# Attention loop of a hybrid block: logits moved behind the values, fill pieces regrouped

**Trace summary.** How to read it: one execution, slowest core, us unless ns; L and a number is a source line. 1 busy time by engine, 2 the same in 40 slices (tenths; PEclk the granted TensorE clock), 3 DMA queues, 4 the chain that set the end, 5 groups by cost and what they waited for, 6 DMA issues and landing times.

```text
span 793.1 us, 9542 instructions
## 1 busy us (share of the span) xinstructions
PE 778.2 (98%) x3851; PEld 639.7 (81%) x3851; DVE 373.1 (47%) x576; ACT 254.6 (32%) x421; POOL 25.4 (3%) x45
## 2 busy tenths in 40 slices
PE   6999999999999999999999999999999999999996
PEld 6988888788666688888889888888888888888885
DVE  4688434356877444252446443343344444223224
ACT  6444221244455232322333322232233233123111
POOL 5000000012100000000000000000000000000000
PEclk9999999999999999999999999999999999999999
DMA  7434333211111035322421333233333223322302
GB/s 228 126 100 141 124 107 106 58 50 54 54 54 47 8 107 192 104 76 105 140 73 54 107 107 90 73 103 107 106 107 106 69 91 109 124 87 74 139 0 107
DMA packets 61916, 75.64 MB, mean 95 GB/s; under 512 B 3680, under 2 KB 49840, under 8 KB 61872
## 3 DMA queue, kind: packets, MB, share of 16 engines
q1 hardware_dynamic: 61872, 75.02, 29.5%
HBM read 72.92 MB, written 2.10 MB: 95 GB/s over the span
## 4 chain that ended last, share of the span: by engine, by line
PE 71%; issue 1%; DVE 0%; ACT 0%; POOLq 0%; POOL 0%; DVEq 0%; ACTq 0%
PE bank L1146 22%; PE bank L1148 22%; PE bank L1147 22%; PE bank L1367 1%; PE bank L1335 1%; PE bank L1352 1%; PE bank L1158 0%; PE bank L1342 0%; PE bank L1339 0%; ACT square_out L449 0%; DVE probs L978 0%; ACT x L684 0%; DVE yfT_lo L955 0%; DVE work L873 0%; DVE x L1118 0%
## 5 line engine op out<-in xcount | busy, mean ns | idle before, releaser
L1146 PE MATMUL bank<-hT_hi,w_hi 128*128 128x512 f32 (+1 forms) x680 | 261.2, 384 | 2.1 <-DVE hT_lo L709 2.1
L1148 PE MATMUL bank<-hT_hi,w_lo 128*128 128x512 f32 (+1 forms) x680 | 257.2, 378 | 0.0
L1147 PE MATMUL bank<-hT_lo,w_hi 128*128 128x512 f32 (+1 forms) x680 | 257.0, 378 | 0.0
L725 DVE TENSOR_TENSOR w_lo<-stage,w_hi 128x1024 fp32r<-128x1024 f32 x125 | 152.4, 1223 | 221.8 <-ACT w_hi L469 213.2
L469 ACT ACTIVATE w_hi<-stage 128x1024 fp32r<-128x1024 f32 x127 | 133.4, 1053 | 132.0 <-PE bank L1148 127.4
L1146 PEld LDWEIGHTS bank<-hT_hi,w_hi 128*128 128x128 f32 x680 | 128.8, 189 | 26.1 <-POOL w_lo L412 2.3
L1148 PEld LDWEIGHTS bank<-hT_hi,w_lo 128*128 128x128 f32 x680 | 128.7, 189 | 23.8
L1147 PEld LDWEIGHTS bank<-hT_lo,w_hi 128*128 128x128 f32 x680 | 128.8, 189 | 21.7
L1146 PE MATMUL bank<-w_hi,aT_hi 128*128 128x512 f32 x176 | 68.5, 389 | 0.0
L1147 PE MATMUL bank<-w_lo,aT_hi 128*128 128x512 f32 x176 | 68.5, 389 | 0.0
L1148 PE MATMUL bank<-w_hi,aT_lo 128*128 128x512 f32 x176 | 68.5, 389 | 0.0
(11 more groups left out here) (175 smaller groups left out, 765.3 us busy)
## 6 DMA issues: line engine op xcount, KB each, us to landing
stage<-in_w_in SPq DMA_DIRECT2D x21, 1024.0 KB, 5.2
stage<-in_w_gate SPq DMA_DIRECT2D x11, 1024.0 KB, 5.3
stage<-in_w_up SPq DMA_DIRECT2D x11, 1024.0 KB, 5.3
stage<-in_w_down SPq DMA_DIRECT2D x22, 512.0 KB, 4.4
stage<-in_w_out SPq DMA_DIRECT2D x4, 1024.0 KB, 5.0
x_nat<-in_x SPq DMA_DIRECT2D x4, 512.0 KB, 5.7
stage<-in_w_br_mlstm SPq DMA_DIRECT2D x4, 512.0 KB, 3.5
stage<-in_w_br_fox SPq DMA_DIRECT2D x4, 512.0 KB, 4.6
```

The lines of the kernel that those rows point to most:

```text
L725: dve.tensor_tensor(ring(w_lo, g), staged(g), ring(w_hi, g).bitcast(F32), ALU.subtract).then_inc(lo_split, 1)
L1146: pe.matmul(o, a_hi, b_hi, start=first, stop=False)
L1147: pe.matmul(o, a_hi, b_lo, start=False, stop=False)
L1148: return pe.matmul(o, a_lo, b_hi, start=False, stop=last)
```

**Timings so far.**

| | before |
|---|---|
| time, median of 3 runs | 794.84 us |
| the profiled execution, its own time | 794.99 us |
| span in its trace | 793.1 us |
| TensorE matmuls busy | 778.2 us (98%) |
| VectorE busy | 373.1 us (47%) |
| ScalarE busy | 254.6 us (32%) |
| granted TensorE clock, mean | 0.996 |

**Reference program.**

```python
# z = rmsnorm(x) @ w_in + b_in, split into the parts below; SEQ = 512, D_MODEL = 1024
y_m = rmsnorm_per_head(mlstm(mq, mk, mv, mi, mf)) * mlstm_norm_g * sigmoid(mo)
...
for blk in range(s // Q_BLOCK):                      # Q_BLOCK = 128, eight heads of 64
    logits = (jnp.einsum("bhtd,bhsd->bhts", q[:, :, lo:hi], k[:, :, :hi]) * scale
              + (cum[:, :, lo:hi, None] - cum[:, :, None, :hi]))
    p = jax.nn.softmax(jnp.where(mask, logits, -jnp.inf), axis=-1)
    outs.append(jnp.einsum("bhts,bhsd->bhtd", p, v[:, :, :hi]))
...
mix = jax.nn.sigmoid(gm) * (y_m @ w_br_mlstm[l]) + jax.nn.sigmoid(gf) * (y_f @ w_br_fox[l])
x = x + mix @ w_out[l]
x = x + swiglu(rmsnorm(x, norm2_g[l]), w_gate[l], w_up[l], w_down[l])
```

**Patch.** In pair v's turn TensorE did: transposes of v, logits of v+2, one piece of fill (two in the first pairs), values of v, one piece or none. It now does: transposes of v, two pieces, values of v, logits of v+2. Eight new pieces, the two mLSTM products of the first mixing step, follow the 32 gate pieces: four pieces run ahead of the loop, 32 in it, four behind it. The banks of the mixing step change, and the fourth gate's tanh moves into the loop.

```diff
--- before.py
+++ after.py
@@ -1041,9 +1041,9 @@
                             dve.wait_ge(fox_pv, FOX_PAIRS)
                         s = mix_sum[b % 2]
 
-                        dve.scalar_tensor_tensor(out=s[:, :], in0=work[2 + j][:, :], scalar=1.0, in1=psum[2 * j][:, :],
+                        dve.scalar_tensor_tensor(out=s[:, :], in0=work[2 + j][:, :], scalar=1.0, in1=psum[YM_BANKS[j]][:, :],
                                                  op0=ALU.add, op1=ALU.mult).then_inc(mix_step, 1)
-                        dve.scalar_tensor_tensor(out=work[0][:, :], in0=work[4 + j][:, :], scalar=1.0, in1=psum[2 * j + 1][:, :],
+                        dve.scalar_tensor_tensor(out=work[0][:, :], in0=work[4 + j][:, :], scalar=1.0, in1=psum[YF_BANKS[j]][:, :],
                                                  op0=ALU.add, op1=ALU.mult).then_inc(mix_step, 1)
                         dve.wait_ge(mix_step, 3 * b + 2)
                         dve.tensor_tensor(s[:, :], s[:, :], work[0][:, :], ALU.add).then_inc(mix_step, 1)
@@ -1405,38 +1405,54 @@
                 if k == KD - 1:
                     last.then_inc(used, 1)
 
-            pieces = iter(range(4 * KD))
-            gate_piece(next(pieces))
+            def ym_branch_piece(i):
+
+                j, k = i // KB, i % KB
+                g = G_BR + 4 + j
+                if i == 0:
+                    pe.wait_ge(ymT_lo_ready, H_M)
+                if k == 0:
+                    pe.wait_ge(lo_split, g + 1)
+                    take(YM_BANKS[j], (mix_step, 3 * j + 1))
+                three(psum[YM_BANKS[j]][:, :], ring(w_hi, g)[:, k, :], ring(w_lo, g)[:, k, :], ymT_hi[:, k, :],
+                      ymT_lo[:, k, :], k == 0, k == KB - 1)
+
+            def fill(i):
+                if i < 4 * KD:
+                    gate_piece(i)
+                else:
+                    ym_branch_piece(i - 4 * KD)
+
+            pieces = iter(range(4 * KD + 2 * KB))
+            fill(next(pieces))
             mlstm_transpose(2)
-            gate_piece(next(pieces))
-            gate_piece(next(pieces))
+            for _ in range(3):
+                fill(next(pieces))
             for v in range(FOX_PAIRS):
                 fox_transpose(v)
+                if v == 0:
+                    mlstm_transpose(3)
+                fill(next(pieces))
+                fill(next(pieces))
+                fox_values(v)
                 if v + 2 < FOX_PAIRS:
                     fox_logits(v + 2)
-                if v == 0:
-                    mlstm_transpose(3)
-                for _ in range(FILL_BEFORE[v]):
-                    gate_piece(next(pieces))
-                fox_values(v)
-                for _ in range(FILL_AFTER[v]):
-                    gate_piece(next(pieces))
-            assert next(pieces, None) is None
+            for i in pieces:
+                fill(i)
 
 
             for c in range(4):
                 for n in range(4):
                     if c:
                         z_columns(G_BR + 6 * c + n, GATE_BANKS[n], (gate_tanh, 4 * c + n + 1))
-                if c == 0:
-                    pe.wait_ge(ymT_lo_ready, H_M)
                 for j in range(2):
                     g, b = G_BR + 6 * c + 4 + j, 2 * c + j
-                    pe.wait_ge(lo_split, g + 1)
-                    columns(g, 2 * j, (mix_step, 3 * b + 1), ymT_hi, ymT_lo, 0, KB, False)
+                    if c:
+                        pe.wait_ge(lo_split, g + 1)
+                        columns(g, YM_BANKS[j], (mix_step, 3 * b + 1), ymT_hi, ymT_lo, 0, KB, False)
                     if b == 0:
                         pe.wait_ge(yfT_lo_ready, KB)
-                    columns(g, 2 * j + 1, (mix_step, 3 * b + 2), yfT_hi, yfT_lo, KB, KB)
+                    columns(g, YF_BANKS[j], (mix_step, 3 * b + 2), yfT_hi, yfT_lo, KB, KB)
 
 
             for r in range(ROWS):
@@ -1510,10 +1526,9 @@
 N_FIRST = 3
 FOX_Y = 0
 SPLIT_AT = (1, 2, 6, 10)
-TANH_AT = (2, 6, 11)
-FILL_BEFORE = (2, 2) + (1,) * 14
-FILL_AFTER = (1, 0, 1, 1, 1, 1, 1, 1, 1, 0, 0, 1, 1, 1, 0, 0)
-GATE_BANKS = (6, 4, 5, 7)
+TANH_AT = (2, 6, 10, 14)
+GATE_BANKS = (6, 2, 3, 7)
+YM_BANKS, YF_BANKS = (4, 5), (0, 1)
 V_BANKS = ((2, 3, 0, 4), (5, 6, 7, 1))
 
 
```

**After the run.** The edit cost 1.4% of the run time.

The changed kernel takes 806.12 us (median of 4 runs, 805.88 to 806.81) against 794.96 us for the kernel before on the same chip: 1.4% slower, ratio 1.0140, 95% interval 1.0128 to 1.0152. Measured once more on another chip it is 805.20 against 794.84 us, ratio 1.0134 (1.0116 to 1.0153).

A forecast was written before the change was run, and what follows sets the result against it. TensorE was taken to set the time, almost never idle over the attention. New waits of 14 us, less 1.5 for a removed wait and 2.5 saved, gave +10 us: 804.5 us, between 797.5 and 810, slower with chance 0.85.

The forecast's parts named there:

- The mechanism: Attention loop: both copies of pair v, and the gate tanh, queue behind the next pair's softmax; new waits in all 14 us.
- waits for copies and bank 0: Attention pairs: TensorE waits 0.7 us per full pair, less for short pairs, 1.1 to 1.3 in some; about 8 us.
- waits for bank 7 in pairs 2, 6, 10: First piece waits for the bank a gate tanh frees after the softmax: 2.5, 1.7 and 2.5 us.
- wait for bank 0 behind the loop: Before the first mLSTM product, now in bank 4 and no longer in bank 0: wait of 1.5 us removed.
- fewer tiling changes and entries into fill: Per pair about one array tiling change saved, some 0.17 us each, plus some fill entries: 2 to 3 us.
- transposes of the last mLSTM head and of pair 1: Waits ahead of these transposes: the prediction had no term for them.
- start of the output projection: Wait where the output projection begins, after the mixing: the prediction had no term for it.
- the waits for the copies: Full pair: copies ready 3.1 us after the logits, TensorE after 2.4; 0.7 us wait, 1.1 to 1.3 with something between.
- The step that failed: End of the mixing: the sum counted only the removed 1.5 us wait and no cost for the new banks.
- The prediction's best case: Copies get in ahead, so only the removed wait and tiling changes count: 790.5 us; chance of faster 0.11.
- The saving: Attention pairs: about one tiling change fewer per pair, some 0.17 us each, and fewer fill entries; 2 to 3 us.

**Why the prediction was right, and where it missed.**

**The main cause.** The change issues the logits of pair v+2 behind the values of pair v, right ahead of the transposes of pair v+1. VectorE and ScalarE work in order, and their lists still had the row maxima and the exponentials of pair v+2 ahead of the tanh and the copies of pair v+1 that TensorE needs next. So TensorE waited 11.5 us in the loop: 5.8 us in three waits for bank 7, which the tanh frees, 3.0 us in three waits for bank 0, which holds the products with the values, and 2.7 us for the copies. That move alone, in the kernel before, took 806.66 us against 795.41; with that move undone and the rest of the change kept, 794.54 us; with the move kept and only the two engines' lists reordered so that copies and tanh go first, 792.53 us. With the whole change kept and only each gate tanh one pair earlier on ScalarE it took 799.68 us, and the waits for bank 7 were gone.

**The mechanism** had been forecast so: both copies and the tanh would queue behind the softmax of the next pair. The time was put at 804.5 us (797.5 to 810); 806.12 was measured. The pieces of the sum:

| term | forecast | trace |
|---|---|---|
| waits for copies and bank 0 | +8 us | +5.7 |
| waits for bank 7 in pairs 2, 6, 10 | 2.5, 1.7, 2.5 | 2.2, 1.4, 2.2 |
| wait for bank 0 behind the loop | -1.5 | -1.5 |
| fewer tiling changes and entries into fill | -2.5 (2 to 3) | -2.0 |
| transposes of the last mLSTM head and of pair 1 | none | +0.3 |
| start of the output projection | none | +1.2 |
| sum | +10 (the terms add up to 10.7) | +9.5 |

The two rows of waits make 14.7 us, which the prediction wrote as 14; with 794.84 us before, +10 gives 804.8 and not 804.5. Neither slip matters at this range.

The -2.0 is worked out: the stretch from the last mLSTM value product to the last mixing step grew by 8.3 us, while the listed waits in it grew by 11.5 + 0.3 - 1.5 = 10.3. As listed waits come out somewhat too small (removing 4.5 us of them shortened the stretch by 5.3 us), the true saving is rather larger.

**Sized too high: the waits for the copies.** A full pair was put at 0.7 us without anything in between, and at 1.1 to 1.3 with a weight split or the taking of bank 0. Measured were 0.79 in pairs 3 and 11 (with a split), 0.88, 1.20 and 0.90 at the three takings of bank 0, 0.2 to 0.4 in four of the shorter pairs, and nothing in the others. A part of the difference is that each estimate added full durations with a lag for each start, while the operations in fact begin before the recorded end of the one ahead: VectorE's maxima run from 226.55 to 227.84, the split starts at 227.76, ends at 228.98, and the copy starts at 228.89. That is 0.2 us of the 0.3 to 0.5; the rest was not taken apart.

**The step that failed: the sum held nothing for the end of the mixing.** The prediction had no term for the new banks, as if they were neutral. They are not: the output projection takes banks 4 to 7 at its start. Before, those held gates, which had long been freed, and the projection (w_hi) followed the mixing's last product (yfT) at once. Now bank 5 holds the last mLSTM product, which only the last mixing step frees (L1044). Timelines, before and then after:

```profile
379.34 0.39 PE L1148 MATMUL bank<-yfT_hi,w_lo 128*128 128x512 f32 x1
...
379.56 0.39 PE L1146 MATMUL bank<-w_hi,mixT_hi 128*128 128x512 f32 x1
```

```profile
389.49 0.39 PE L1148 MATMUL bank<-yfT_hi,w_lo 128*128 128x512 f32 x1
...
390.70 0.47 PE L1146 MATMUL bank<-w_hi,mixT_hi 128*128 128x512 f32 x1 [0.83 <-DVE mix_sum L1044]
```

TensorE waits 0.8 us there, and from the last mixing step to the end all traces with the new banks need 414.5 or 414.6 us, those with the old ones 413.3 and 413.4. That is 1.2 us of cost; no run changed the banks alone. The same goes in small for the last mLSTM head: without pair 2's logits ahead of them its transposes wait 1.2 us and not 0.7.

That the sum came so near is in part luck: waits put some 3 us too high made up for the terms that it held at nothing (1.5 us) and for a saving that by this table is 0.5 us smaller.

The prediction's best case was that no new wait appears, 790.5 us. The kernel with the two engines' lists reordered has none left in the loop and takes 792.53 us; the 1.2 us at the output projection and the 0.3 us ahead of the transposes make up most of the difference.

**The saving was of the right kind.** Pair 5's turn has the same work in both kernels and no wait in either: from its first transpose to pair 6's first took 231.52 to 235.33, 3.81 us, before, and 237.02 to 240.59, 3.57 us, after. The Trainium skill, "TensorEngine Tiling (Array Packing)", section Key Properties, says that changing the tiling mode drains TensorE. The trace agrees as far as it goes: weight loads behind such a change show a pause, 0.17 us ahead of the logits and behind the values, 0.36 us ahead of the values, and the new order has one such change fewer in this turn. It also has one entry into fill fewer, and the 0.24 us is both together.

**What the traces leave over.** By trace the change costs 9.5 us; the two measurements say 11.2 and 10.4 us. In the first trace 1.8 us lie ahead of everything the change touches, where the granted TensorE clock was 0.51 between 10 and 20 us, against 0.83 before. The second trace of the same kernel shows 0.83 there and no such loss. It comes from an execution of 804.59 us, 0.6 us below the median of 805.20, which is most of what is left there; the four executions lie between 803.93 and 806.88. No run took the rest apart.

**What to carry to other kernels.**

When work is moved on the engine that sets the time, move it in the lists of the engines that serve it too: on in-order engines the operation that the busy engine needs next must not stand behind the one that was only just made possible. The same order of TensorE's work cost 1.4% with the old lists and gained 0.3% with the new ones. And when buffers are swapped, look at who takes them next, stages later: the bank that was freed last, and that the following stage needed at its start, made TensorE wait 0.8 us.

**What the runs showed that was not expected.**

VectorE and ScalarE have the time for this order: with the copies ahead of the softmax in their lists, a full pair's softmax goes from the first maximum at 219.15 to its second division at 221.66 in the shadow of one pair's turn, and none of the waits of the loop is left. The start of a run differs by up to 1.8 us from one execution to the next (last mLSTM value product at 200.3 to 202.1 us), with granted clocks of 0.51 to 0.84 between 10 and 20 us: a difference of 0.2% in one trace is not yet one between kernels.
